# Scan stage: ScalarE writes the high half of the first 40 weight units, GpSimd the low half

### Which function is being tuned?

```python
def hgrn2_mixer(h, w_in, lb, o_gain, w_out):
    B, L, _ = h.shape
    z = (h @ w_in).astype(jnp.float32)
    q, f_fwd, f_bwd, i, gate = jnp.split(
        z, [D_HGRN_F, 2 * D_HGRN_F, 3 * D_HGRN_F, 3 * D_HGRN_F + D_HGRN_V], axis=-1)
    q = jax.nn.silu(q).reshape(B, L, N_HGRN_HEADS, HGRN_KEY_DIM)
    v = i.reshape(B, L, N_HGRN_HEADS, HGRN_VAL_DIM)
    o = _hgrn_direction(q, v, f_fwd, lb[0], False) + _hgrn_direction(q, v, f_bwd, lb[1], True)
    o = rms_norm(o, o_gain.reshape(N_HGRN_HEADS, HGRN_VAL_DIM)).reshape(B, L, D_HGRN_V)
    o = o * jax.nn.silu(gate)
    return o.astype(h.dtype) @ w_out
```

### What was edited?

In the scan stage's first 40 units, ScalarE copies `raw` into the high half (`unit_high`), at fixed places of its list; GpSimd only subtracts to get the low half, once the high half is there. The waits for the landed load and for the free slot go to ScalarE with the copy. Unit 0's copy stands in front of the norm's root, unit 1's behind the root, units 2 and 3 behind head 0's two gates, and those of a head behind pairing steps 1, 3, 5, 7 and behind the copies of the turned keys. Units 40 and later are split by GpSimd alone, as before.

```diff
--- before.py
+++ after.py
@@ -721,6 +721,11 @@
         def _(pool):
             one = ones[:, 0:1].to_broadcast([P, 1024])
 
+            def low_half(unit, slot):
+
+                pool.wait_ge(w_high, unit + 1)
+                nc.gpsimd.tensor_tensor(wsp[:, slot, 1, :], raw[:, slot, :], wsp[:, slot, 0, :], ALU.subtract).then_inc(w_split, 1)
+
             def split(unit, slot, n_slot, first=False):
 
                 pool.wait_ge(w_land[slot], n_slot)
@@ -785,7 +790,7 @@
             feed(0)
             with pool.Fori((U_DN[0] + CH) // 2, (U_HG + 40) // 2) as i:
                 for slot in range(2):
-                    split(i * 2 + slot, slot, i * 16 + 16)
+                    low_half(i * 2 + slot, slot)
             split(U_HG + 40, 0, 8 * (U_HG + 40) + 16)
             for k in range(3, KEPT):
                 pool.wait_ge(p_oh, k + 1)
@@ -1177,8 +1182,18 @@
                         down_high(2 + k // 2)
                     finish(n + 1, k, layer == 0)
 
+            def unit_high(j):
+
+                unit = U_HG + j
+                act.wait_ge(w_land[j % 2], 8 * (unit - j % 2) + 16)
+                act.wait_ge(w_used, unit - 1)
+                A(wsp[:, j % 2, 0, :], raw[:, j % 2, :], ACT.Copy).then_inc(w_high, 1)
+
             feed(0)
-            norm(2)
+            unit_high(0)
+            norm_root(2)
+            unit_high(1)
+            norm_copy(2)
             act.wait_ge(g_lb, 3)
             A(lbt[:, :, :], lbt[:, :, :], ACT.Exp).then_inc(g_lba, 1)
 
@@ -1282,8 +1297,11 @@
 
                 prev, nxt = hd > 0, hd < 7
                 pair_keys(hd, 1)
+                unit_high(hg(hd, 1))
                 pair_keys(hd, 2)
                 pair_keys(hd, 3)
+                if nxt:
+                    unit_high(hg(hd, 2))
                 if not nxt:
                     for k in range(KEPT):
                         act.wait_ge(x_done, k + 1)
@@ -1297,16 +1315,22 @@
                     gate_f(hd + 1, 0, hg(hd, 0))
                     gate_f(hd + 1, 1, hg(hd, 1))
                 pair_keys(hd, 5)
+                if nxt:
+                    unit_high(hg(hd, 3))
                 pair_keys(hd, 6)
                 if nxt:
                     gate_q(hd + 1, hg(hd, 2))
                 pair_keys(hd, 7)
+                if nxt:
+                    unit_high(hg(hd, 4))
                 place_near(hd)
                 place_far(hd, QB)
                 if not nxt:
                     gate_o(7)
                 place_far(hd, HB)
                 k_copy(hd)
+                if nxt:
+                    unit_high(hg(hd, 5))
                 v_copy(hd)
                 if nxt:
                     decays(hd + 1)
@@ -1314,7 +1338,9 @@
                 state_copy(hd)
 
             gate_f(0, 0, 0)
+            unit_high(2)
             gate_f(0, 1, 1)
+            unit_high(3)
             decays(0)
             keys(0)
             gate_q(0, 2)
```

### Where does the old version spend its time?

How to read it: one execution, slowest core, us unless ns; L and a number is a source line. 1 busy time by engine, 2 the same in 40 slices (tenths; PEclk the granted TensorE clock), 3 DMA queues, 4 the chain that set the end, 5 groups by cost and what they waited for, 6 DMA issues and landing times.

```text
span 2575.6 us, 46523 instructions
## 1 busy us (share of the span) xinstructions
PE 2527.0 (98%) x18795; PEld 2276.2 (88%) x18795; DVE 1878.8 (73%) x2285; ACT 1085.6 (42%) x1766; POOL 1356.4 (53%) x787
## 2 busy tenths in 40 slices
PE   7998999999999999999999999999999999999998
PEld 7997999999999999999888888888787888878877
DVE  5398888476777777787776767777667677777776
ACT  3116888133333534333444444445234333443333
POOL 3230000337888888873322322224445888889881
PEclk9999999999999999999999999999999999999999
DMA  5010000113444554333111111111312444553422
GB/s 170 25 42 9 0 0 0 50 58 127 138 145 154 199 190 157 118 114 110 42 34 34 37 37 37 35 34 29 104 43 99 149 143 157 202 200 115 176 100 81
DMA packets 179812, 237.94 MB, mean 92 GB/s; under 512 B 9778, under 2 KB 118660, under 8 KB 179622
## 3 DMA queue, kind: packets, MB, share of 16 engines
q1 hardware_dynamic: 165078, 204.08, 23.7%
q10 hardware_dynamic: 14544, 31.15, 3.2%
HBM read 170.80 MB, written 64.40 MB: 91 GB/s over the span
## 4 chain that ended last, share of the span: by engine, by line
PE 84%; DVE 8%; issue 4%; ACT 2%; POOL 1%; DMA 0%; SPq 0%; ACTq 0%; DVEq 0%; POOLq 0%
PE ps L2111 32%; PE ps L2372 11%; PE ps L2415 10%; PE ps L2369 5%; PE ps L2370 5%; PE ps L2412 5%; PE ps L2413 5%; PE ps L2254 3%; PE ps L2488 2%; PE ps L2454 1%; DVE kk L1952 1%; ACT prob L933 1%; PE ps L2200 1%; PE ps L2526 1%; ACT kk L1213 1%
## 5 line engine op out<-in xcount | busy, mean ns | idle before, releaser
L729 POOL TENSOR_TENSOR wsp<-raw,ones 128x1024 fp32r<-128x1024 f32 x78 | 155.1, 1989 | 950.9 <-PE ps L2111 914.3
L2111 PE MATMUL ps<-xh,wsp 128*128 128x348 f32 (+2 forms) x2624 | 623.6, 358 | 9.1 <-DVE xl L1365 8.1
L2111 PEld LDWEIGHTS ps<-xh,wsp 128*128 128x128 f32 x2624 | 449.8, 189 | 55.1 <-issue 11.1
L751 POOL TENSOR_TENSOR wop<-sw,wop 128x512 fp32r<-128x512 f32 x196 | 303.0, 1557 | 71.1 <-ACT wop L1005 71.1
L2111 PE MATMUL ps<-xl,wsp 128*128 128x348 f32 (+2 forms) x1312 | 334.0, 351 | 0.0
L751 POOL TENSOR_TENSOR wop<-raw,wop 128x512 fp32r<-128x512 f32 x168 | 276.0, 1643 | 91.1 <-ACT wop L1005 89.3
L1005 ACT ACTIVATE wop<-sw 128x512 fp32r<-128x512 f32 x196 | 123.5, 631 | 338.1 <-POOL sw L741 196.6
L2111 PEld LDWEIGHTS ps<-xl,wsp 128*128 128x128 f32 x1312 | 232.3, 189 | 24.4
L2415 PE MATMUL ps<-oph,wop 128*128 128x512 f32 x784 | 246.2, 394 | 1.4 <-POOL wop L751 1.4
L731 POOL TENSOR_TENSOR wsp<-raw,wsp 128x1024 fp32r<-128x1024 f32 x78 | 208.0, 2667 | 6.1
L2412 PE MATMUL ps<-oph,wop 128*128 128x260 f32 x784 | 205.5, 283 | 2.4 <-ACT acc L1048 1.6
(11 more groups left out here) (346 smaller groups left out, 6368.6 us busy)
## 6 DMA issues: line engine op xcount, KB each, us to landing
raw<-in_w SPq DMA_DIRECT2D x128, 512.0 KB, 4.0
opf<-hidden_operands SPq DMA_DIRECT2D x49, 520.0 KB, 5.9
opf<-hidden_operands SPq DMA_DIRECT2D x49, 512.0 KB, 5.8
raw<-in_c_w_in SPq DMA_DIRECT2D x40, 512.0 KB, 3.8
hidden_operands<-part SPq DMA_DIRECT2D x41, 260.0 KB, 4.7
hidden_operands<-part SPq DMA_DIRECT2D x41, 256.0 KB, 4.1
hidden_operands<-hid ACTq DMA_DIRECT2D x28, 260.0 KB, 2.0
hidden_operands<-hid ACTq DMA_DIRECT2D x28, 256.0 KB, 2.0
```

The source lines that it names most:

```text
L729: nc.gpsimd.tensor_tensor(wsp[:, slot, 0, :], raw[:, slot, :], one, ALU.mult).then_inc(w_high, 1)
L751: nc.gpsimd.tensor_tensor(operand(g, 1), a, operand(g, 0), ALU.subtract).then_inc(t_low, 1)
L2111: ins = M(ps[:, 3 * s + c, 0:n], w(a, k), b(k)[:, c0:c0 + n], start=(k == first and a == 0 and b is xa), stop=(k == last and a == 1))
```

### How fast was the old version?

| what | value |
|---|---|
| time, median of 3 runs | 2574.91 us (2573.55 to 2577.2) |
| span of the profiled execution | 2575.6 us |
| TensorE matmul busy | 2527.0 us (98%) |
| VectorE busy | 1878.8 us (73%) |
| GpSimd busy | 1356.4 us (53%) |
| ScalarE busy | 1085.6 us (42%) |
| mean granted TensorE clock | 0.994 |
| chain that ended last, by engine | PE 84%, DVE 8%, issue 4%, ACT 2%, POOL 1% |

### What was predicted before the run?

TensorE was taken to bound the scan; entry stalls of +14.7 us less the 4.1 us wait gave +10.6 us, hence 2585.5 us, range 2578 to 2591, with 81% on slower by over 0.2%.

### Faster or slower?

New time over old: 1.0071, so slower.

| | before | after |
|---|---|---|
| time, median of 5 runs | 2574.91 us (2573.55 to 2577.2) | 2594.0 us (2593.09 to 2594.34) |
| ratio, 95% interval | | 1.0071 [1.0059, 1.0083] |
| span of the profiled execution | 2575.6 us | 2591.6 us |
| VectorE busy | 1878.8 us | 1788.1 us |
| GpSimd busy | 1356.4 us | 1282.7 us |

A forecast was written before the change was run, and what follows sets the result against it.

The forecast's parts named there:

- the steady heads don't lose: Steady heads of the scan: ScalarE's copies fit its idle time, and low halves still end before TensorE needs them.
- the whole wait of TensorE for the tile of the turned output: Six heads of the scan: TensorE's 4.1 us wait for the normed tile was expected to go, -4 us.
- The three stalls: Start of the scan: TensorE waits for late halves of units 0, 1 and 2, +7.7, +4 and +3 us.
- the 2.41 that the prediction took from a later unit: Start of the scan: each low half was taken to end 2.41 us behind ScalarE's copy of about 1.06 us.
- its own shift of 4 us: Unit 2: head 0's first gate, ahead of its copy, was to move by unit 1's 4 us.
- the sum held the stalls alone: Whole kernel: entry stalls of +14.7 us less the 4.1 us wait gave +10.6 us, without a clock term.
- The rival named as strongest: MLP's end and heads: freed VectorE hides late copies and delays TensorE less, about 2570 us; faster by over 0.2% given 6%.

### Why was the prediction wrong in its size and right in its place?

The main cause of the measured 19.1 us: at the way from the MLP into the scan, ScalarE comes to the high halves of the first three weight units late in its list, behind the last square of the MLP, the norm's root and head 0's first gate. TensorE stands still for 7.95, 4.17 and 3.50 us and then runs the units behind the stalls at a mean granted clock of 0.82, 0.81 and 0.87, which costs 7.0 us more. With these three copies back on GpSimd alone the kernel took 2570.9 us, against 2594.0 with the change whole and 2574.9 without it.

- **That the steady heads don't lose: right.** The prediction said that ScalarE's copies fit its idle time and that the low halves still end in time. With 37 of the 40 copies on ScalarE and the first three on GpSimd no unit of the entry waited, and the time was 4.0 us under the kernel before. The gain was forecast as 4.1 us, the whole wait of TensorE for the tile of the turned output, which VectorE wrote late because GpSimd's work stretched its small operations. The wait is gone in the trace after, and in the head that was read VectorE's last two updates of `kk` ahead of that tile take 0.70 and 0.68 us instead of 2.27 and 2.88. That the gain equals this one wait is partly luck: the weight loads' wait for the copied state also fell, from 5.7 to 4.8 us, and 3.9 us were gained in all. By the Trainium skill, page "SBUF — State Buffer", section "SBUF: two separate sides", a GpSimd operation that reads SBUF and a VectorE operation with two SBUF inputs lock each other out of a shared port pair for a whole instruction. The trace agrees: the two stretched updates ended 0.55 and 0.56 us behind the GpSimd operations beside them (1494.78 and 1497.58), and products that read one input from PSUM took 1.21 to 1.24 us with and without GpSimd beside them.
- **The three stalls: right.** Forecast 7.7, 4 and 3 us, 14.7 together; measured 7.95, 4.17 and 3.50, 15.6 together. The first two low halves took 2.7 us and not the 2.41 that the prediction took from a later unit. For the third, the prediction had TensorE ready at 1228.4, where its own shift of 4 us gives 1228.0, since unit 2's first product started at 1224.04 before; that is 0.4 us of the 0.5 by which the forecast fell short there.
- **The step that failed: the sum held the stalls alone.** It took it that TensorE, once its weights are there, works as fast as before. It did not: units 0, 1 and 2 took 15.9, 15.8 and 12.8 us instead of 13.2, 13.2 and 11.1. That term is 7.0 us, and it alone carries the time from the forecast 2585.5 (with 0.9 us more of stall, 2586.4) to 2594, past the upper bound of 2591. With constant matmuls put into the stalls, so that its longest wait there was 0.38 us, the weights came no sooner, the clock was 1.00 and the kernel took 2586.8 us: what the sum had forecast without the clock. The page before does not show this term, since its clock row stands at 9 in every slice, and the kernel before has no stall at this place. Its trace has the price elsewhere: from 218.70 to 225.60 us, in layer 0's attention, the granted clock was 0.51, after TensorE had waited 2.56 us for ScalarE at 218.01, and score products that otherwise took 0.32 us took 0.49. That TensorE drops to its lower level of 1.2 GHz when it is idle and returns to 2.4 GHz when it is busy is what the Trainium skill says on the page "TensorE: Matmul & The Clock Gate", section "What's actually happening"; the windows agree, with 0.60 to 0.92 granted in and behind the stalls of 8 and 4 us and 1.00 where they were filled.
- **The rival named as strongest, that the freed VectorE closes the MLP earlier and hides ScalarE's late copies: it didn't happen.** ScalarE's last square waits for VectorE's addition of the last down product, and it ended 3.9 us behind that product after the change and 4.0 us before it; the stall in front of unit 0 was 7.95 us in full.

The terms close. From the first product of the scan to the first level product of head 0, in us over the kernel before, with the heads' 3.9 us gained (from the trace) where they are on ScalarE:

| what ScalarE writes | entry | of it stalls | lower clock | entry less heads' gain | measured |
|---|---|---|---|---|---|
| units 0 to 39 (the change) | +22.6 | 15.6 | 7.0 | +18.7 | +19.1 |
| units 0 to 39, TensorE busy in the stalls | +15.5 | 15.6 | 0 | +11.6 | +11.4 |
| units 0 to 2 only | +20.6 | 15.6 | 5.0 | +20.6 | +20.6 |
| units 1 to 39 | +11.9 | 7.7 | 4.2 | +8.0 | +8.0 |
| units 3 to 39 | 0.0 | 0 | 0 | -3.9 | -4.0 |

### What carries over to other kernels?

When work moves from an engine with a short list to one that works down a long list in order, look first at the seams between stages: the steady loop may have room while the first items of the next stage come behind the last of the one before. Here 3 of 40 copies cost 22.6 us and the other 37 won 4. Price a stall of TensorE as the wait plus what it loses at the lower clock behind it: in these runs 4.2 to 7.0 us on top of 7.7 to 15.6 us of waiting. A clock row of 9 in every slice doesn't say that the lower level never comes; ask the trace before for the granted clock in short windows behind its waits.

### What was not expected of the hardware?

- A stall of 4.17 us had a lower clock behind it: the mean grant was 0.60 within it and 0.88 over the 14.56 us of the unit behind it, where unit 0 just ahead had run at 1.00. The 1.9 us ahead of that stall were 18 products one column wide, so that the stall alone was enough is not shown; the same 18 products without a stall, in the kernel before, left the clock at 1.00 at this place.
- The lower level also comes without a stall. In the kernel before the granted clock was 0.51 from 1935.60 to 1939.10 us, behind 2.0 us of 18 such products, with TensorE busy in 5.46 of the 5.60 us ahead; two products of 128x512 took 1.06 us there and 0.62 us behind it.
- The same stall costs differently from kernel to kernel, and the granted clock shows where. Behind a stall TensorE works for a time at 1.2 GHz (a grant of 0.50) and then at 2.4 GHz (1.00) again. How long it worked at 1.2 GHz in units 0, 1 and 2, and how much longer than in the kernel before each unit took, in us:

| what ScalarE writes | at 1.2 GHz | longer by |
|---|---|---|
| units 0 to 39 (the change) | 5.75, 6.15, 3.41 | 2.75, 2.58, 1.67 |
| units 0 to 2 only | 3.05, 4.68, 3.14 | 1.52, 1.91, 1.53 |
| units 1 to 39 | 0, 3.47, 5.89 | 0.1, 1.37, 2.79 |

Summed over the units, a microsecond at the lower level cost about 0.45 us in each of the three. In front of unit 0 TensorE stood still for 7.95 us in the first two, which do the same work up to there; the clock fell 3.5 us into the stall in one and 4.2 us into it in the other, and came back 2.7 us further into the unit in the first. In front of unit 2 of the changed kernel the clock was still 1.00 through the stall of 3.50 us and fell 0.5 us after TensorE was back at work. Over the three stalls that was 7.0 against 5.0 us. The runs of each of these two kernels lay within 1.3 us, so it is hardly scatter between executions; what sets the moment at which the clock falls was not tried.

- Matmuls on constants, whose result nobody reads, hold the clock at 1.00 as well as real ones and gave back 7.2 us (2594.0 to 2586.8).
